# Turning 64-wide blocks instead of whole 128-wide chunks in the last level of a triangular inverse

**Profiler page.** One profiled execution on the slowest core, in us unless ns is written; L12 is line 12 of the kernel. 1 busy time (PEld: TensorE's weight loads), 2 busy tenths in 40 slices (PEclk: granted clock), 3 DMA queues, 4 the chain that ended last, 5 costly groups with the idle time before them and its releaser, 6 DMA issues.

```text
span 613.5 us, 12342 instructions; the slowest of 8 cores (607.1 to 613.5 us)
## 1 busy us (share of the span) xinstructions
PE 560.4 (91%) x5075; PEld 507.4 (83%) x5075; DVE 390.3 (64%) x968; ACT 311.4 (51%) x645; POOL 45.9 (7%) x75
## 2 busy tenths in 40 slices
PE   7669989949999999999999999899999998998974
PEld 4457789938899888998889988799888998998863
DVE  5666598442835678536965566755689637766784
ACT  5647754314647345761636724366446555354641
POOL 6221000000000100100001010010100101000000
PEclk9669998969999999999999999999999999999998
DMA  7832044540330434300250042220333501324620
GB/s 177 264 117 70 1 146 137 140 145 1 106 103 1 138 82 129 85 2 1 82 143 1 3 138 78 78 71 2 115 101 74 143 2 36 114 76 135 208 72 34
DMA packets 75578, 54.43 MB, mean 89 GB/s; under 512 B 16561, under 2 KB 73728, under 8 KB 75522
## 3 DMA queue, kind: packets, MB, share of 16 engines
q1 hardware_dynamic: 75522, 53.64, 31.0%
HBM read 52.32 MB, written 1.31 MB: 87 GB/s over the span
## 4 chain that ended last, share of the span: by engine, by line
PE 72%; DVE 13%; DMA 5%; ACT 5%; issue 3%; SPq 2%; POOL 0%; DVEq 0%; POOLq 0%; ACTq 0%
PE ps L1589 28%; PE ps L1583 22%; DVE w_lo L1051 5%; PE ps L2028 2%; ACT w_hi L739 2%; PE ps L1740 2%; DMA x_in<-in_x 2%; PE ps L1604 1%; PE ps L2035 1%; DMA by_rows<-inverse 1%; PE ps L2008 1%; PE ps L1997 1%; PE ps L1888 1%; PE ps L2001 1%; DMA inverse<-b_inv 1%
## 5 line engine op out<-in xcount | busy, mean ns | idle before, releaser
L1589 PE MATMUL ps<-w_hi,xn_hi 128*128 128x256 f32 x512 | 151.7, 296 | 0.0
L1589 PE MATMUL ps<-w_lo,xn_hi 128*128 128x256 f32 x512 | 147.9, 289 | 0.0
L1589 PE MATMUL ps<-w_hi,xn_lo 128*128 128x256 f32 x512 | 147.7, 288 | 0.0
L1051 DVE TENSOR_TENSOR w_lo<-w_raw,w_hi 128x512 fp32r<-128x512 f32 x172 | 111.5, 684 | 10.0 <-ACT w_hi L739 9.5
L1583 PE MATMUL ps<-xn_hi,w_hi 128*128 128x512 f32 (+1 forms) x240 | 92.2, 384 | 14.2 <-DVE w_lo L1051 14.2
L1589 PEld LDWEIGHTS ps<-w_hi,xn_hi 128*128 128x128 f32 x512 | 97.4, 190 | 0.8 <-DVE w_lo L1051 0.3
L1589 PEld LDWEIGHTS ps<-w_hi,xn_lo 128*128 128x128 f32 x512 | 97.3, 190 | 0.6
L1589 PEld LDWEIGHTS ps<-w_lo,xn_hi 128*128 128x128 f32 x512 | 97.5, 190 | 0.2
L1583 PE MATMUL ps<-xn_lo,w_hi 128*128 128x512 f32 (+1 forms) x240 | 91.0, 379 | 0.0
L1583 PE MATMUL ps<-xn_hi,w_lo 128*128 128x512 f32 (+1 forms) x240 | 90.9, 379 | 0.0
L739 ACT ACTIVATE w_hi<-w_raw 128x2048 fp32r<-128x2048 f32 (+1 forms) x44 | 82.3, 1876 | 5.1 <-DMA w_raw<-in_w_out 4.7
(11 more groups left out here) (328 smaller groups left out, 1067.6 us busy)
## 6 DMA issues: line engine op xcount, KB each, us to landing
w_raw<-in_w_in SPq DMA_DIRECT2D x19, 1024.0 KB, 6.3
w_raw<-in_w_in SPq DMA_DIRECT2D x24, 512.0 KB, 5.3
x_in<-in_x SPq DMA_DIRECT2D x8, 512.0 KB, 6.2
w_raw<-in_w_mem_kv SPq DMA_DIRECT2D x4, 1024.0 KB, 7.7
w_raw<-in_w_out SPq DMA_DIRECT2D x8, 512.0 KB, 5.2
w_raw<-in_w_out SPq DMA_DIRECT2D x4, 640.0 KB, 4.9
x_in<-in_mem SPq DMA_DIRECT2D x2, 512.0 KB, 6.0
w_raw<-in_w_out SPq DMA_DIRECT2D x4, 256.0 KB, 4.9
```

What stands on the lines that cost most here:

```text
L1051: ins = dve.tensor_tensor(low, w_raw[at], w_hi[at].bitcast(F32), ALU.subtract)
L1589: return pe.matmul(dst, (xh, xh, xl)[term][:, k, :], (wh, wl, wh)[term][:, k, :], start=(j == 0), stop=(j == UNIT - 1))
```

**Old kernel.**

| | before |
|---|---|
| median of 3 runs | 616.74 us (615.26 to 616.84) |
| the profiled execution | 615.19 us |
| its span, slowest core | 613.5 us (cores 607.1 to 613.5) |
| TensorE (PE) busy | 560.4 us, 91% |
| VectorE (DVE) busy | 390.3 us, 64% |
| ScalarE (ACT) busy | 311.4 us, 51% |
| granted TensorE clock, mean of a core | 0.968 to 0.983 of full speed |

**Reference program.**

```python
def gated_delta_rule(q, k, v, g, beta):
    ...
    a_mat = jnp.where(strict, jnp.einsum('bhcid,bhcjd->bhcij', k_beta, k) * decay, 0.0)
    t_mat = a_mat + jnp.eye(l, dtype=q.dtype)
    u = lax.linalg.triangular_solve(t_mat, v * beta[..., None], left_side=True, lower=True,
                                    unit_diagonal=True)
    w = lax.linalg.triangular_solve(t_mat, k_beta * jnp.exp(gc)[..., None], left_side=True,
                                    lower=True, unit_diagonal=True)
    ...
    def step(s, inp):
        q_c, w_c, u_c, a_c, k_c, gl_c = inp
        v_new = u_c - jnp.einsum('bhld,bhde->bhle', w_c, s)
        o = jnp.einsum('bhld,bhde->bhle', q_c, s) + jnp.einsum('bhlm,bhme->bhle', a_c, v_new)
        s = s * gl_c[..., None, None] + jnp.einsum('bhld,bhle->bhde', k_c, v_new)
        return s, o
```

**Change tried.** In the last level, the eight 128x128 turns of `minv` are replaced by sixteen 64x64 ones. The turn of a chunk's lower right block (rows and columns 64 to 127, into bank 5) is issued just ahead of that chunk's first product, which reads rows 0 to 63 and writes partitions 64 to 127 of bank 2. The turns of the upper left blocks (into bank 4) follow after the products. ScalarE copies the lower right blocks and waits for `g_a` instead of `g_c`; VectorE copies the upper left ones. The second products wait for `g_x` and `g_mt0` alone, and write bank 2 instead of bank 4. The last operation of VectorE is a copy instead of an addition to what `minv_t` held there; the off-diagonal quarters of `minv_t` keep what the first level's whole turn wrote.

```diff
@@ ScalarE
-                act.wait_ge(S["g_c"], (ABOVE + 1) * h + 3)
-                act.activation(minv_t[:, 4:NC, :], ps[:, 5, :].rearrange("p (c t) -> p c t", c=4),
+                act.wait_ge(S["g_a"], ABOVE * h + 3)
+                act.activation(minv_t[64:P, :, 64:P], ps[0:64, 5, :].rearrange("p (c t) -> p c t", c=NC),
                                ACT.Copy).then_inc(S["g_mt0"], 1)
@@ VectorE
                 dve.wait_ge(S["g_c"], (ABOVE + 1) * h + 3)
-                dve.tensor_copy(minv_t[:, 0:4, :], ps[:, 4, :].rearrange("p (c t) -> p c t", c=4)).then_inc(S["g_mt"], 1)
+                dve.tensor_copy(minv_t[0:64, :, 0:64], ps[0:64, 4, :].rearrange("p (c t) -> p c t", c=NC)).then_inc(S["g_mt"], 1)
...
                 dve.wait_ge(S["g_c"], (ABOVE + 1) * (h + 1))
-                dve.tensor_tensor(mt_high, ps[0:64, 4, :].rearrange("p (c b) -> p c b", c=NC), mt_high, ALU.add)\
+                dve.tensor_copy(mt_high, ps[0:64, 2, :].rearrange("p (c b) -> p c b", c=NC))\
                     .then_inc(S["g_mt"], 1)
@@ TensorE
                 pe.wait_ge(S["g_m"], ABOVE * h + 3)
+                low64, high64 = slice(0, 64), slice(64, P)
                 for c in range(NC):
-                    mm = pe.matmul(ps[64:P, 2, c * 64:(c + 1) * 64], ex[0:64, c, 64:P], minv[0:64, c, 0:64],
+                    pe.transpose(ps[0:64, 5, c * 64:(c + 1) * 64], minv[high64, c, high64], ident[high64, high64])
+                    mm = pe.matmul(ps[high64, 2, c * 64:(c + 1) * 64], ex[low64, c, high64], minv[low64, c, low64],
                                    start=(c == 0), stop=(c == NC - 1), skip_group_check=True)
                 mm.then_inc(S["g_a"], 1)
                 for c in range(NC):
-                    mm = pe.transpose(ps[:, 4 + c // 4, (c % 4) * P:(c % 4 + 1) * P], minv[:, c, :], ident[:, :])
+                    mm = pe.transpose(ps[0:64, 4, c * 64:(c + 1) * 64], minv[low64, c, low64], ident[low64, low64])
                 mm.then_inc(S["g_c"], 1)
                 fill(h, "b6", cum)
                 pe.wait_ge(S["g_x"], ABOVE * h + 3)
-                pe.wait_ge(S["g_mt"], ABOVE * h + 2)
                 pe.wait_ge(S["g_mt0"], ABOVE * h + 3)
                 for c in range(NC):
-                    mm = pe.matmul(ps[0:64, 4, c * 64:(c + 1) * 64], xx[64:P, c, :], minv_t[64:P, c, 64:P],
+                    mm = pe.matmul(ps[0:64, 2, c * 64:(c + 1) * 64], xx[64:P, c, :], minv_t[64:P, c, 64:P],
                                    start=(c == 0), stop=(c == NC - 1), skip_group_check=True)
                 mm.then_inc(S["g_c"], 1)
```

**Effect.** New time over old: 1.0513, so slower.

The kernel became slower: 647.11 us (median of 4 runs, 644.45 to 651.5) against 616.0 us (4 runs, 615.02 to 616.84), a ratio of 1.0513 with a 95% interval of 1.0449 to 1.0576. That is 31.1 us more where 2 us less was forecast. Ratios with an interval leave out executions in which the cores of one die ran at a lower clock and took longer (two of the eleven of the kernel that alternates in fours, none of the eight here).

The account below looks back on a forecast made before the run. TensorE was taken as the bound: 1.07 us of products plus 0.51 us of turns make 1.58 us instead of 2.09; six heads give 2.1 to 3.0 us, counted as 2.0, so 614.7 us, between 612.6 and 617.2.

Parts of the forecast that it names:

- Step 1: Last level, products to turns to projections: TensorE has no idle time, only its time counts; `w_lo` waits take part back.
- Step 2: Lower right turns between the last level's products, on other rows and columns: they hide, products stay at 1.07 us.
- Step 3: Eight upper left turns after the products: one half as wide takes half the time, about 0.064 us, about 0.51 us together.
- Step 4: Last level: turns and products don't overlap, each change drains the array, 0.07 us sixteen times a head; 621 us; slower 0.09.

**Why the prediction was wrong.**

**The main cause.** The forecast was 614.7 us, 2 us less than before; the kernel took 647.11 us, 31.1 us more. In the last level of the inverse the change puts each turn between two products, and TensorE pays about 0.13 us whenever it goes from a turn to an ordinary float32 product or back: sixteen times a head. The level grew from 1.90 to 3.99 us, 12.5 us in six heads. The changes are half of that stretch (16 x 0.13 = 2.1 us), and the granted clock falls from 1.00 to 0.50 (2.4 to 1.2 GHz) in or just behind 43 of the 48 such stretches (6 heads on 8 cores), for 3.4 to 10.2 us each; by the records of the clock that costs about 18.7 us a core. Both parts go with the order alone: with the same sixteen turns issued in two groups around the products the kernel took 616.79 us, 1.0015 of the time before (0.9990 to 1.0041), instead of 647.11 us.

**Step 1, TensorE bounds this part: right.** The copies on the other engines were no reason to wait, before or after. All of the loss is TensorE time. The prediction also let waits for `w_lo` elsewhere take part of a saving back; in the one kernel whose level did get shorter (0.26 us a head, 1.6 us in all, interleaved turns written as ordinary products) the time fell by at least that, 2.2 to 4.8 us.

**Step 2, turns on other strips of the array hide behind the products: wrong, and the step that failed.** It was read from the level below, where 32-wide passes on two strips (sets of rows and columns of the array) take 0.019 us each. All of those passes belong to ordinary products. They suggest that changing strips is free, and it is: with the interleaved turns written as ordinary products with the identity, sixteen products took the 1.08 us of eight, the level 1.64 us, near the forecast 1.58 us, and the kernel 613.04 us (ratio 0.9943). They say nothing of two modes side by side. With real turns a pair took 0.43 us instead of 0.134 us, and the same 0.43 us when the turns were put on the products' own rows. The Trainium skill, in TensorEngine Tiling (Array Packing), under Key Properties, says that a change of the tiling mode drains TensorE, and not just one of the tile. The run with ordinary products agrees about the tile: passes on the two tiles start 0.01 us apart. But turns and products here are all 64x64 and each change costs 0.13 us all the same, so a turn has to be counted as a mode of its own.

**Step 3, a 64-wide turn takes half of a 128-wide one, 0.064 us: about right.** A group of eight took 0.56 us with the change next to it, against 0.51 us forecast; by the step from four turns to eight it is 0.055 us each. Even so, with two changes of mode a level of grouped 64-wide turns takes 2.20 us against 1.90 us for whole turns: halving the width while doubling the number saves nothing on its own.

**Step 4, the way to the other side: right mechanism, two sizes off.** The prediction named a stall at each of sixteen changes, gave it 0.07 us, which no row showed, and the time 621 us. By its own terms, 16 x 0.07 = 1.1 us more a head (the 0.5 us saved and the 0.5 us of turns that no longer hide cancel), six heads give 6.7 us and the time is 623.4 us. The stall is 0.13 us, from alternating in groups of four (2.46 us for the level with 4 changes) and one by one (3.99 us with 16). At 0.13 us the sum comes to about 629 us. The remaining 18 us go with the clock, which the forecast left out altogether.

**Why the clock fell.** Not because of the turns: with the same number in groups it fell behind none of 48 levels. The Trainium skill, in TensorE: Matmul & The Clock Gate, under Part 4: PE-mode transpose, says that transpose-mode work doesn't count as busy for the clock in the same way as other work. With grouped turns, 1.1 us of them a head, the clock stayed at 1.00, so at this amount it made no difference. TensorE time lost is enough to bring it down: with grouped turns and a plain pause of 2.44 us in their wake it fell in 47 of 48 levels, and the kernel took 653.24 us. The same page of the Trainium skill, in Part 1, has the clock set by how busy TensorE has been lately, and this run agrees. With the alternation in every second head only, the clock fell behind 17 of 24 alternating levels and none of 24 grouped ones. Four changes a head (0.26 us more than grouped) left it up everywhere: 619.0 us.

**What stays open.** Why TensorE stalls at this change was not looked into; only that it goes with turns next to products and not with rows, strips or banks. An ordinary product with the identity differs from a turn in its mode and in its passes, two instead of one, and no run parts the two. That a pause brings the clock down makes lost time the likely cause of the fall in the changed kernel too, but it doesn't rule out that the alternation adds something of its own. The kernel with ordinary products gained some 2 us more than its shorter levels explain (0.6 to 3.2 us by the interval).

**What to carry to other kernels.**

Count the changes between turns and ordinary products as a cost of their own, and keep turns in groups; here work on another strip of the array overlapped only with work of the same kind. If a small turn must stand between float32 products on other rows and columns of the array, try it as a product with the identity: here two passes that overlap cost less than one with a stall on either side. When a change leaves TensorE waiting for a microsecond or two in a stretch without other work, price the granted clock behind it as well; here it cost more than the stall, and neither shows in the busy share.

**What was not expected of the hardware.**

- A change between a turn and an ordinary float32 product costs 0.13 us, in tiles of the same size.
- Ordinary 64x64 products on two disjoint quarters of the array overlap fully: 32 passes in 1.08 us, 16 alone in 1.07 us.
- A stall of about 2 us a head halved the clock for 3.4 to 10.2 us in or behind 43 of 48 levels, and so cost more than twice its own length: 31.1 us for 12.5 us of stall, and 36.5 us for 14.6 us of pause.
- The busy time of TensorE rose from 560.4 to 598.4 us and its share from 91 to 92%, though hardly any work was added: products at half clock take longer, and records that overlap hide a stall.
